# The sum of squares of the norms behind the MLPs: six chunks added on VectorE, then one matmul, in a hybrid trunk on 8 cores

### Which function is being tuned?

```python
def rmsnorm(x, g):
    xf = x.astype(jnp.float32)
    y = xf * lax.rsqrt(jnp.mean(xf * xf, axis=-1, keepdims=True) + EPS)
    return (y * g.astype(jnp.float32)).astype(x.dtype)

for l in range(DEPTH):                       # DEPTH = 4, D_MODEL = 1024, D_FF = 4096
    ...                                      # sh1, sc1, g1, sh2, sc2, g2 from c
    h = modulate(rmsnorm(x, norm_g[l, 0]), sh1, sc1)
    y = even_mixer(h, ...) if l % 2 == 0 else odd_mixer(h, ...)
    x = x + g1[:, None, :] * y
    h = modulate(rmsnorm(x, norm_g[l, 1]), sh2, sc2)
    x = x + g2[:, None, :] * (jnp.square(jax.nn.relu(h @ w_ff1[l])) @ w_ff2[l])
x = rmsnorm(x, final_g)
```

### What was edited?

For the even ni above 0, ScalarE writes the square of chunk 0 in fp32 into `tmpw[s]`. VectorE adds the squares of chunks 1 to 4 to it, and writes the sum with chunk 5's into chunk 5's bf16 buffer. TensorE has one matmul for these six chunks, and one each for chunks 6 and 7. The buffers of chunks 1 to 4 come free with VectorE's addition.

```diff
@@ -164,6 +164,11 @@
         rows += [(q, "s", lo, lo + 288) for lo in (0, 288) for q in range(4)]
     n = -(-len(rows) // len(segs(b)))
     return [(i,) + rows[i] for i in range(n * s, min(n * s + n, len(rows)))]
+
+
+def added(b, ni, s, k):
+
+    return isinstance(ni, int) and ni > 0 and ni % 2 == 0 and 0 < k < 5
 
 
 def by_act(i):
@@ -365,14 +370,19 @@
         def stat_mm(b, ni, s, k):
 
             o, n = span(b, s)
+            k0 = 5 if ni > 0 and ni % 2 == 0 else 0
+            if k0 and k == 0:
+                return
             slot = next_sq()
-            if k == 0:
+            if k < k0:
+                return
+            if k == k0:
                 if ni % 4 == 1:
                     pe.wait_ge(*at("var", b, ni // 2, s))
                 elif ni > 0:
                     pe.wait_ge(*at("lnr", b, ni - 1, s))
-            pe.wait_ge(*at("sq", b, ni, s, k))
-            pe.matmul(ps.tiles[NRING + s][:, 0:n], onesM[:, :], slot[:, 0:n], start=(k == 0), stop=(k == KC - 1)).then_inc(
+            pe.wait_ge(*at("sqsum", b, ni, s) if k0 and k == k0 else at("sq", b, ni, s, k))
+            pe.matmul(ps.tiles[NRING + s][:, 0:n], onesM[:, :], slot[:, 0:n], start=(k == k0), stop=(k == KC - 1)).then_inc(
                 *inc("sqfree", b, ni, s, k))
 
         def ahead_mm(s, k):
@@ -654,14 +664,20 @@
 
             i = sqn["n"]
             sqn["n"] += 1
-            sqn["keys"].append(key)
+            sqn["keys"].append((("sqadd" if added(*key) else "sqfree"),) + key)
+            sig.value[("buffer",) + key] = i % NSQ
             if i >= NSQ:
-                act.wait_ge(*at("sqfree", *sqn["keys"][i - NSQ]))
+                act.wait_ge(*at(*sqn["keys"][i - NSQ]))
             return sqs[i % NSQ]
 
         def square(b, ni, s, k):
             o, n = span(b, s)
-            slot = next_sq(b, ni, s, k)
+            if ni > 0 and ni % 2 == 0 and k == 0:
+
+                act.wait_ge(*at("f", b, ni // 2 - 1, 31, LAST[b]))
+                slot = tmpw[s]
+            else:
+                slot = next_sq(b, ni, s, k)
             if ni > 0:
                 act.wait_ge(*at("x", b, ni, s, k))
             act.activation(out=slot[:, 0:n], in_=x[:, k, o:o + n], func=AF.Square).then_inc(*inc("sq", b, ni, s, k))
@@ -981,6 +997,20 @@
                 dve.tensor_tensor(out=x[:, k, 0:NSAMP], in0=x[:, k, 0:NSAMP], in1=tms[:, k % 4, :], op=ALU.add)
             dve.scalar_tensor_tensor(out=x[:, k, po:po + pn], in0=t[:, po - o:n], scalar=msc(l, m_g, k),
                                      in1=x[:, k, po:po + pn], op0=ALU.mult, op1=ALU.add).then_inc(*inc("x", b, ni, s, k))
+
+        def add_squares(b, ni, s, k):
+
+            o, n = span(b, s)
+            slot = sqs[0 if known is None else known[("buffer", b, ni, s, k)]]
+            dve.wait_ge(*at("sq", b, ni, s, k))
+            if k > 1:
+                dve.wait_ge(*at("sqadd", b, ni, s, k - 1))
+            if k < 5:
+                dve.tensor_tensor(out=tmpw[s][:, 0:n], in0=tmpw[s][:, 0:n], in1=slot[:, 0:n], op=ALU.add).then_inc(
+                    *inc("sqadd", b, ni, s, k))
+            else:
+                dve.tensor_tensor(out=slot[:, 0:n], in0=tmpw[s][:, 0:n], in1=slot[:, 0:n], op=ALU.add).then_inc(
+                    *inc("sqsum", b, ni, s))
 
         def out_residual(b, l):
             ni = 2 * l + 1
@@ -1264,6 +1294,8 @@
                     ada(l + 1, oc // 4)
             for i, (g, s) in enumerate(f2_order(b)):
                 residual(b, l, 2 * l + 2, 5, s, g, ("f2", b, l, s, g))
+                if 0 < g < 6:
+                    add_squares(b, 2 * l + 2, s, g)
                 if b == 0 and l == DEPTH - 1:
                     if i in (8, 17):
                         scale(1, 0, i // 17, 0, 4)
```

### What does the profiler show before the change?

One profiled execution on the slowest core, in us unless ns is written; L12 is line 12 of the kernel. 1 busy time (PEld: TensorE's weight loads), 2 busy tenths in 40 slices (PEclk: granted clock), 3 DMA queues, 4 the chain that ended last, 5 costly groups with the idle time before them and its releaser, 6 DMA issues.

```text
span 3154.9 us, 52629 instructions; the slowest of 8 cores (3144.2 to 3154.9 us)
## 1 busy us (share of the span) xinstructions
PE 2955.5 (94%) x19120; PEld 1544.8 (49%) x19120; DVE 1369.8 (43%) x2545; ACT 1147.8 (36%) x2057; POOL 228.1 (7%) x435
## 2 busy tenths in 40 slices
PE   3889999899999899999999889999999989999997
PEld 1555664556655466545655334444444334444443
DVE  2565415753145643276423464136422564146422
ACT  3455304442044632155323353134412353134411
POOL 1020101000000100010000010001000010000000
PEclk9999999999999999999999999999999999999999
DMA  9556873378732388543337634344443234444441
GB/s 190 97 95 103 146 125 63 61 117 134 119 60 49 49 134 138 83 82 58 77 55 150 138 61 84 71 83 77 77 81 67 42 61 84 78 76 83 72 81 54
DMA packets 53354, 280.27 MB, mean 89 GB/s; under 512 B 7888, under 2 KB 14464, under 8 KB 23920
## 3 DMA queue, kind: packets, MB, share of 16 engines
q0 software_dynamic: 36944, 250.56, 46.8%
q1 hardware_dynamic: 16160, 26.34, 3.5%
HBM read 506.72 MB, written 13.24 MB: 165 GB/s over the span
## 4 chain that ended last, share of the span: by engine, by line
PE 83%; DVE 6%; issue 4%; ACT 4%; DMA 2%; POOL 0%; DVEq 0%; ACTq 0%; SPq 0%; POOLq 0%
PE ps L415 76%; PE ps L375 2%; PE ps L471 2%; DVE tmpn L953 1%; PE ps L448 1%; DMA ring<-w_ada 1%; DMA C<-bs 1%; ACT h L699 1%; PE ps L400 1%; DVE x L982 1%; DVE tmpn L1236 0%; DVE cb L1022 0%; DVE x L1284 0%; PE ps L594 0%; ACT vnb L832 0%
## 5 line engine op out<-in xcount | busy, mean ns | idle before, releaser
L415 PE MATMUL ps<-h,ring 128*128 128x384 bf16 (+1 forms) x7360 | 1407.9, 351 | 26.1 <-DVE aext L1096 12.8
L415 PEld LDWEIGHTS ps<-h,ring 128*128 128x128 bf16 x7360 | 718.5, 99 | 670.0 <-issue 66.5
L415 PE MATMUL ps<-fbuf,wide 128*128 128x384 bf16 (+1 forms) x5120 | 966.1, 347 | 0.1
L415 PEld LDWEIGHTS ps<-fbuf,wide 128*128 128x128 bf16 x5120 | 499.4, 98 | 441.4 <-issue 1.9
L1257 DVE TENSOR_TENSOR fbuf<-tmpw 128x384 bf16<-128x384 f32 (+1 forms) x640 | 396.4, 623 | 512.0 <-ACT tmpw L871 511.9
L667 ACT ACTIVATE sq<-x 128x384 bf16<-128x384 f32 (+1 forms) x344 | 191.0, 561 | 982.6 <-DVE x L982 950.7
L871 ACT ACTIVATE tmpw<-ps 128x384 f32<-128x384 f32 (+1 forms) x640 | 339.3, 533 | 562.8 <-PE ps L415 559.3
L982 DVE SCALAR_TENSOR_TENSOR x<-ps,modsP,x 128x256 f32<-128x256 f32 (+2 forms) x320 | 203.5, 641 | 683.3 <-PE ps L415 683.3
L699 ACT ACTIVATE h<-tmpn,modsP 128x512 bf16<-128x512 f32 (+2 forms) x320 | 191.2, 634 | 53.1 <-DVE tmpn L953 51.0
L953 DVE SCALAR_TENSOR_TENSOR tmpn<-x,modsP,rs 128x384 f32<-128x384 f32 (+2 forms) x304 | 180.7, 635 | 67.2 <-ACT rs L675 50.2
L415 PE MATMUL ps<-mo,ring 128*128 128x384 bf16 (+1 forms) x640 | 138.2, 364 | 34.4 <-ACT mo L760 33.2
(11 more groups left out here) (128 smaller groups left out, 1541.1 us busy)
## 6 DMA issues: line engine op xcount, KB each, us to landing
ring<-w_ff POOLq DMA_DIRECT2D x64, 1024.0 KB, 10.7
wide<-w_ff POOLq DMA_DIRECT2D x64, 1024.0 KB, 10.1
ring<-w_ada POOLq DMA_DIRECT2D x48, 1024.0 KB, 10.7
ring<-w_even POOLq DMA_DIRECT2D x28, 1024.0 KB, 11.7
ring<-w_odd POOLq DMA_DIRECT2D x24, 1024.0 KB, 10.1
x<-x_b POOLq DMA_DIRECT2D x3, 1536.0 KB, 38.8
y_b<-x SPq DMA_DIRECT2D x3, 1536.0 KB, 9.9
xahead<-x_b POOLq DMA_DIRECT2D x4, 1024.0 KB, 7.9
```

The costliest lines, as they stand in the source:

```text
L415: mm = pe.matmul(t[:, 0:n], wt[:, k, oc * 128:(oc + 1) * 128], src[:, k, o:o + n], start=(k == 0), stop=(k == nk - 1))
```

### How fast was the old version?

| | us |
|---|---|
| median of 3 runs | 3149.63 (3149.16 to 3150.84) |
| the profiled execution's own time | 3156.51 |
| span of its slowest core, the one that the profile shows | 3154.9 |
| spans of the 8 cores | 3144.2 to 3154.9 |
| granted TensorE clock of the cores, mean over the span | 0.980 to 0.986 of full speed |
| TensorE (PE) busy | 2955.5, 94% of the span |
| VectorE (DVE) busy | 1369.8, 43% |
| ScalarE (ACT) busy | 1147.8, 36% |

### What was expected?

TensorE was taken as the limit in the second MLP product. Dropping 100 sum matmuls saves 9.6 + 8.6 = 18.2 us, additions hidden: 3149.6 less 18.2 gives 3131.4 us, range 3126.5 to 3137.

### What happened to the run time?

The edit saved 0.56% of the run time.

The ratio of the changed kernel's time to the time before is 0.9944, 95% interval 0.9932 to 0.9957: of 3149.63 us, 17.6 us less (13.5 to 21.4). The profiled execution took 3129.08 us, with a span of 3127.5 us on its slowest core (3124.3 to 3127.5 over the eight). The metric is the slowest core, and which core that is changes from run to run; the mean span of all the cores is 3126.9 us in these four runs and 3145.9 us in the 13 runs of the kernel before that were taken beside the experiments, 19.0 us less.

A forecast was written before the change was run, and what follows sets the result against it.

The forecast's parts named there:

- TensorE sets the pace of these stages: Second MLP products: TensorE is the limit; second block's period is 7.12 us for 33 matmuls of 512 columns, 0.216 us each.
- The additions are hidden: VectorE, second MLP products: 100 additions of some 0.7 us each stay hidden; chunk five's sum finds its operand ready.
- The strongest way to the other side: VectorE, waiting for ScalarE's square, holds up TensorE; half the additions' time exposed, 35 us, gives 3166 us; slower: 0.03.
- None of the removed matmuls lies in a tail: Norms behind the four MLPs, both blocks: all 100 dropped matmuls lie in the dense stretch; last two chunks, root, scaling unchanged.
- the squares never hold TensorE up in this stage: First block, second MLP product: residual and square feeding a sum start 6.9 and 6.0 us before it.
- The sum: Both blocks' norms behind the MLPs: 60 matmuls at 0.16 and 40 at 0.216, 9.6 + 8.6 = 18.2 us less.
- The term of the first block: 12 segments of 384 columns each lose five sum matmuls: 60 at 0.16 us, 9.6 us.
- the time outside the stages would stay: Between layers: idle time stays; the slowest core's clock and waits at layer ends may move the result by some microseconds.

### Why was the prediction right?

The main cause of the measured outcome, 17.6 us by the ratio (13.5 to 21.4), is TensorE time that is no longer spent: 100 matmuls that summed squares over the partitions are gone from eight stages in which TensorE runs almost without a pause, and these stages are together 19.0 us shorter (986.3 before, 967.3 after). The forecast was 18.2 us less, 3131.4 us, and rested on four steps.

TensorE sets the pace of these stages, the second products of the MLPs. Right. The second block's stage is 113.69 us long before the change and 111.53 us after; 2.16 us for ten matmuls of 512 columns is 0.216 us each, the price that the forecast had taken from the old period of 7.12 us for 33 matmuls. With matmuls of the same size put back in the places of the removed ones, and all else as changed, the stage was 113.69 us again, the sum of the eight stages was 985.6 us (986.3 before, 967.3 with the change), and the whole time 1.0010 times the old one (1.0000 to 1.0021). With three chunks added instead of six, and 40 matmuls gone instead of 100, the second block's stage was 112.83 us: 0.86 us for four matmuls, the same price.

The Trainium skill's "TensorE: Matmul & The Clock Gate", section "Wait — 56ns, not 53.3ns?", gives 215.7 ns from start to start for 512 columns at the full clock; the trace agrees with 0.216 us. The Trainium skill's "TensorE: Matmul & The Clock Gate", section "Back-to-back issue gap", says that this over-counts in a stream with weight loads and gives some 131 ns for 512 columns; by it the 40 matmuls of the second block would have been worth 5.2 us (an estimate from that figure), while the second block's four stages gave back 8.6 us, so the measurement decides for the first figure.

The additions are hidden. Right, but for about 1 us on two cores. Each takes 0.69 us at 512 columns, close to the 0.7 that was estimated. The changed kernel's last addition is done 4.5 us before the sum that reads it, and with all the additions left out the second block's stage is the same 111.53 us and the whole time 0.9947 (0.9929 to 0.9965) beside 0.9944. The strongest way to the other side, VectorE holding up the next product while it waits for ScalarE's square, did not come: it waits 0.89 us for the square and still 4.6 us for a product.

The Trainium skill's "VectorE: DVE Perf Modes", section "The TRN2 errata — SBUF-src ops pay a fixed extra latency per instruction", gives (N + 151) / 0.96 ns for an fp32 addition of two tensors, 691 ns for 512 elements and, by the same formula, 557 for 384 (an estimate); the trace agrees with 693 and about 558, with one of the two tensors in bf16.

The exception to the additions being hidden is in the first block's stage of layer 3, where VectorE also scales tokens of the second block. A weight load, issued by GpSimd, waits for one of these scalings, and with the additions ahead of it VectorE gets there later: the load is issued 54.65 us into the stage, against 52.95 us with the additions left out, on all eight cores. On core 7 the weights then come too late for TensorE; the changed kernel there (timeline: start us, us, instruction, idle before it):

```profile
1632.28 0.53 POOL L1380 DMA_DIRECT2D wide<-w_ff  x1 [37.81 <-DVE tmpn L969]
1643.05 7.15 PE L425 MATMUL ps<-fbuf,wide 128*128 128x384 bf16 x43 [1.13 <-DMA wide<-w_ff]
```

On core 3 TensorE waits 0.74 us at the same place; on both cores it goes on 0.25 us after the weights have landed. In the two other kernels with additions single cores wait 0.3 to 0.5 us there; with the additions left out, and in the kernel before, none does.

None of the removed matmuls lies in a tail, and the squares never hold TensorE up in this stage. Nearly right; the second half was a step too far. In the first three layers of the first block TensorE waits once in the stage, for the square of chunk seven of the second segment, whose residual stands behind the scaling of the first segment on VectorE. The kernel before, layer 0, core 1 (timeline: a pause of VectorE in that scaling, and the sum that waits):

```profile
503.09 0.48 DVE L953 SCALAR_TENSOR_TENSOR tmpn<-x,modsP,rs 128x256 f32<-128x256 f32 x1 [0.27 <-issue]
...
511.24 0.32 PE L375 MATMUL ps<-sq,onesM 128*128 128x384 bf16 x1 [1.94 <-ACT sq L667]
```

and the changed kernel at the same place, where the scaling has no such pause:

```profile
498.17 0.88 DVE L969 SCALAR_TENSOR_TENSOR tmpn<-x,modsP,rs 128x256 f32<-128x256 f32 x2 [0.31 <-ACT h L715]
...
506.71 0.32 PE L385 MATMUL ps<-sq,onesM 128*128 128x384 bf16 x1 [1.58 <-ACT sq L683]
```

In layers 0 and 1 this wait is some 0.36 us shorter in the three kernels that have additions in them (the change, the change with five matmuls put back, and the change with three chunks), and not without them, which is why these two stages gave 2.8 us instead of 2.44. In layer 0 it is the pause shown, for which the profile names no wait ("issue"); in layer 1 the root of the first segment reaches VectorE 0.35 us later (2.20 us of waiting against 1.85). Why both go with the additions stays open; it is 0.7 us in all.

The sum. 18.2 us was forecast; the stages gave 19.0. The term of the first block was a little small: 0.16 us was taken for a matmul of 384 columns, and layers 2 and 3 show 2.44 and 2.42 us for 15, that is 0.162. With it the sum is 9.7 + 8.6 = 18.4, and with the shorter wait 19.1. The whole time by its ratio, 17.6 us less, holds all of these; the spread of single runs is too wide to tell them apart. That the time outside the stages would stay is borne out on average: the mean span of all cores fell by the same 19.0 us. In single executions it moved by some microseconds either way, as the last section shows.

### What carries over to other kernels?

Where TensorE ran without a pause here, a small sum over the partitions cost as much as a product matmul of the same width, 0.216 us at 512 columns and 0.162 at 384, and the period of the stage (33 matmuls in 7.12 us) gave this price beforehand; several tiles whose sum over the partitions is wanted can be added up on an engine that waits, then summed once. Before moving work, look at how long the receiving engine waits in that very stage and whether its last result is ready before its reader: here 6.4 us of waiting for each product took in 0.9 us of waiting for the square and 0.7 us of addition. Look as well at what waits for that engine elsewhere in the stage: here the issue of a weight load came 1.7 us later. Check a small gain by the length of the stage it acts in, which most cores repeated to a tenth of a microsecond, rather than by the whole time, where single runs of one kernel spread by 7 us.

### What did the runs show of the hardware that was not expected?

The stretches between the stages, which do the same work in every kernel here, differ in length by up to some microseconds, and much of that goes with the granted clock. Behind the second product of the second block's layer 0, TensorE has pauses (in the second row it is busy for 26.6 of 30 us); in the kernel before, core 5, the granted clock falls there (stretch, its length, busy us and instructions of PE, PEld, DVE, ACT, POOL, granted clock, DMA share, GB/s):

```profile
2102.97:2130.00 27.03, 25.66 (x116) 11.08 (x114) 21.34 (x36) 20.53 (x29) 5.01 (x16) 1.00 0.59 109
2130.00:2160.00 30.00, 26.62 (x136) 12.35 (x136) 20.93 (x40) 16.29 (x22) 6.05 (x19) 0.94 0.41 71
2160.00:2315.30 155.30, 152.32 (x732) 69.70 (x729) 80.16 (x116) 65.13 (x106) 5.93 (x11) 1.00 0.43 78
```

and in the changed kernel, core 0, at the same place it does not:

```profile
2087.29:2114.30 27.01, 25.48 (x113) 11.09 (x114) 21.33 (x36) 20.54 (x29) 5.01 (x16) 1.00 0.55 106
2114.30:2144.30 30.00, 26.47 (x144) 12.77 (x147) 22.45 (x42) 16.58 (x23) 6.04 (x19) 1.00 0.40 70
2144.30:2297.92 153.62, 149.74 (x707) 68.90 (x720) 78.58 (x114) 64.65 (x105) 5.93 (x11) 1.00 0.43 79
```

The clock goes from its level of 2.4 GHz to that of 1.2 GHz and back. The whole stretch between the two stages is 212.33 us against 210.63, 1.7 us apart, and that is the price of one such fall: over the eight cores of the five kernels the stretch takes 210.6 to 210.7 us on the 15 cores whose clock does not fall in it, 212.3 to 212.5 us on the 23 where it falls once, and 213.7 and 214.1 us on the two where it falls twice. It falls on all eight cores of the kernel before and of the one with three chunks added, and on none of the changed kernel's, although TensorE's pauses are much the same in the rows above.

The stretch from the last such stage of the first block to the first of the second went the other way with the change, 262.3 to 265.3 us, and the clock with it: its mean there is 0.98 before (core 0) and 0.97 after (core 1). Such steps of some microseconds are what a difference of a few tenths of a per cent has to be read against. Why a core's clock falls in one pass and not in another at the same point stays open, and so do the 3 us by which the kernel with the matmuls put back stood above the one before.
